# A gated attention and convolution layer on eight cores: seven convolution taps on VectorE in place of three, in the half of 1152 tokens

### What does this kernel compute?

```python
h = rms_norm(x, norm_pre_w[l], NORM_EPS)
proj = h @ w_in[l]
q, k, v, z_a, u_glu, z_c, ga, gc = jnp.split(proj, split_points, axis=-1)
# ... branch A: differential attention from q, k, v, gated with silu(z_a)
u = u_glu + b_glu[l]
u = u[..., :D_CONV] * jax.nn.sigmoid(u[..., D_CONV:])     # GLU, D_CONV = 1024
u = causal_depthwise_conv(u, w_dw[l], b_dw[l])            # 31 taps per channel
u = layer_norm(u, ln_g[l], ln_b[l], LN_EPS)
u = jax.nn.silu(u) * jax.nn.silu(z_c)
y_conv = u @ w_pw2[l] + b_pw2[l]
# ... merge: sigmoid(ga) * y_attn + sigmoid(gc) * y_conv, W_out, post-norm, residual
```

### What was edited?

In half 0, TensorE sums six groups of four taps in place of seven, and VectorE adds seven single taps in place of three. The tile of weights holds 56 columns of tap weights in place of 24, starting at column 192. Half 1 is untouched, and so are the order of the units and all tiles.

```diff
-        self.taps, self.nq = (3, 7) if half == 0 else (0, 8)
+        self.taps, self.nq = (7, 6) if half == 0 else (0, 8)
...
-    wtap = cw[:, 224:248].rearrange("p (c k) -> p c k", c=8)
+    wtap = cw[:, 192:248].rearrange("p (c k) -> p c k", c=8)
...
     if H.taps:
-        cw[:, 224:248] = inputs['w_dw'][0][0:3].reshape(3, 8, 128).transpose(2, 1, 0).reshape(128, 24)
+        cw[:, 192:248] = inputs['w_dw'][0][0:7].reshape(7, 8, 128).transpose(2, 1, 0).reshape(128, 56)
```

### What does the profiler show before the change?

How to read it: one execution, slowest core, us unless ns; L and a number is a source line. 1 busy time by engine, 2 the same in 40 slices (tenths; PEclk the granted TensorE clock), 3 DMA queues, 4 the chain that set the end, 5 groups by cost and what they waited for, 6 DMA issues and landing times.

```text
span 1105.0 us, 20839 instructions; the slowest of 8 cores (1094.3 to 1105.0 us)
## 1 busy us (share of the span) xinstructions
PE 1059.8 (96%) x7910; PEld 665.7 (60%) x7922; DVE 560.9 (51%) x1219; ACT 324.3 (29%) x519; POOL 125.4 (11%) x220
## 2 busy tenths in 40 slices
PE   3889999999999999999999999999999999999996
PEld 1556557886666677777666566666666666644443
DVE  4684675776557225677768433333333333305333
ACT  3661223332101156676664211111111111102111
POOL 1121010111011101111231011010101100000000
PEclk9999999999999999999999999999999999999998
DMA  9989677563666553330182270544718354065443
GB/s 193 271 134 168 124 130 153 104 115 83 133 126 120 94 116 61 61 83 23 38 140 40 39 114 15 101 68 86 123 31 153 58 95 77 1 191 171 153 152 137
DMA packets 50075, 118.06 MB, mean 107 GB/s; under 512 B 5552, under 2 KB 11952, under 8 KB 46640
## 3 DMA queue, kind: packets, MB, share of 16 engines
q0 software_dynamic: 27648, 62.93, 35.1%
q1 hardware_dynamic: 22320, 53.70, 16.3%
HBM read 162.94 MB, written 16.58 MB: 162 GB/s over the span
## 4 chain that ended last, share of the span: by engine, by line
PE 90%; DMA 3%; issue 2%; DVE 2%; ACT 2%; POOL 1%; DVEq 0%; ACTq 0%; POOLq 0%; SPq 0%
PE ps L1227 23%; PE ps L1034 11%; PE ps L1268 11%; PE ps L1074 7%; PE ps L1249 6%; PE ps L1236 6%; PE ps L1155 6%; PE ps L1113 5%; PE ps L1199 4%; PE ps L1188 3%; PE ps L1098 2%; PE ps L1168 2%; PE ps L1061 2%; DMA wring<-wp 2%; DMA r<-xf 1%
## 5 line engine op out<-in xcount | busy, mean ns | idle before, releaser
L1227 PE MATMUL ps<-hTo,wring 128*128 128x384 bf16 x1536 | 257.6, 326 | 0.0
L1227 PEld LDWEIGHTS ps<-hTo,wring 128*128 128x128 bf16 x1536 | 150.2, 98 | 98.9
L1871 POOL DMA_DIRECT2D wring<-wp x168 | 89.3, 546 | 629.6 <-PE ps L1227 235.5
L1441 ACT ACTIVATE zoz<-zoz 128x384 f32<-128x384 f32 x96 | 50.0, 523 | 308.6 <-DVE zoz L1807 308.6
L1034 PE MATMUL ps<-hTo,wring 128*128 128x384 bf16 x768 | 125.1, 326 | 0.0
L1807 DVE TENSOR_TENSOR zoz<-ps,R 128x384 f32<-128x384 f32 x96 | 53.4, 558 | 128.3 <-PE ps L1227 127.6
L1034 PEld LDWEIGHTS ps<-hTo,wring 128*128 128x128 bf16 x768 | 75.1, 98 | 49.8 <-issue 0.2
L1410 ACT ACTIVATE r<-ps 128x1024 bf16<-128x1024 f32 (+2 forms) x104 | 88.8, 907 | 32.2 <-PE ps L1168 32.2
L1074 PE MATMUL ps<-hTo,wring 128*128 128x384 bf16 x480 | 79.0, 326 | 0.0
L1810 DVE TENSOR_TENSOR zoz<-ps,zoz 128x384 f32<-128x384 f32 x48 | 26.8, 557 | 99.1 <-PE ps L1249 97.1
L1199 PE MATMUL ps<-hTo,wring 128*128 128x384 bf16 x384 | 73.1, 327 | 2.5 <-ACT both L1434 2.5
(11 more groups left out here) (145 smaller groups left out, 1182.0 us busy)
## 6 DMA issues: line engine op xcount, KB each, us to landing
wring<-wp POOLq DMA_DIRECT2D x176, 256.0 KB, 7.3
r<-usc SPq DMA_DIRECT2D x32, 295.2 KB, 6.5
hTo<-xr SPq DMA_DIRECT2D x9, 1024.0 KB, 6.7
r<-xf SPq DMA_DIRECT2D x10, 768.0 KB, 8.6
both<-wop POOLq DMA_DIRECT2D x4, 1024.0 KB, 15.8
zoz<-wop POOLq DMA_DIRECT2D x4, 1024.0 KB, 13.8
r<-wout POOLq DMA_DIRECT2D x4, 1024.0 KB, 20.4
wring<-wout POOLq DMA_DIRECT2D x4, 1024.0 KB, 11.8
```

The costliest lines, as they stand in the source:

```text
L1227: mm = eng.matmul(bank(b0 + k, n), lhsT=wv[:, dc, cs], rhs=M.hTo[:, dc, H.halo + c0:H.halo + c0 + n], start=(dc == 0), stop=(dc == 15))
L1871: eng.dma_start(out=M.wring[:, 4096 * slot + 1024 * c:4096 * slot + 1024 * (c + 1)], in_=io["wp"][k, :, 1024 * c:1024 * (c + 1)]).then_inc ...
```

### What were the times without the change?

| | |
|---|---|
| time, median of 3 | 1106.72 us (1106.72 to 1106.78) |
| profiled execution, its own time | 1106.56 us |
| its span (slowest core, core 0) | 1105.0 us |
| spans of the half 0 cores (0, 2, 4, 6) | 1105.0, 1103.7, 1103.4, 1101.4 us |
| spans of the half 1 cores (1, 3, 5, 7) | 1101.1, 1099.5, 1102.2, 1094.3 us |
| core 0, PE busy | 1059.8 us (96%) |
| core 0, DVE (VectorE) busy | 560.9 us (51%) |
| core 0, ACT (ScalarE) busy | 324.3 us (29%) |
| chain that ended last, share of PE | 90% |
| mean granted TensorE clock, core 0 | 0.994 |

### What happened to the run time?

New time over old: 1.032, so slower.

The change makes the kernel slower: 1143.05 us (median, 1142.89 to 1143.56) against 1106.75 us measured beside it, a ratio of 1.032 with a 95% interval of 1.031 to 1.034, so 36 us more. The predicted 1115.5 us had the sign and a quarter of the size.

A forecast was written before the change was run, and what follows sets the result against it. TensorE bounds core 0 before, VectorE until the last convolution after; 16.5 us of excess less 3.5 carried gives 13 us of waiting, against 4.2 saved: 8.8 us net, so 1115.5 us, range 1107.5 to 1122.

The forecast's parts named there:

- The change saves 4.2 us of TensorE work: Line 1098's convolutions on core 0: 96 of 672 matmuls go, at 0.043 us each, 0.52 us per convolution.
- VectorE gains 63 us and becomes the bound: Four taps for each of 24 token groups, 96 x 0.66 us; VectorE bounds until the last convolution.
- VectorE's cycles are longer than TensorE's by 16.5 us in all up to the last convolution: VectorE's excess over TensorE: 9 us over four GLU cycles, 7.5 us over three za cycles.
- carried lag: Part of VectorE's excess, up to the last convolution, that TensorE need not wait for: 3 to 4 us.
- the two dependences: Third token group waits for ScalarE's first copy, which follows squares waiting for earlier taps; little lag can be carried.
- Behind the last convolution the rest of the taps is hidden: After the last convolution, the remaining taps hide in some 26 us of other TensorE work.
- The 26 us of work: Other TensorE work after the last convolution, some 26 us, in which the remaining taps were to hide.
- 8.8 us predicted: Net loss on the half 0 cores: 13 us of TensorE waiting against 4.2 us saved.

### Why was the prediction wrong?

The main cause of the 36 us: the four added taps per token group give VectorE 69 us more work in a stretch of 143 us in which it had stood idle for 42.5 us. Its own instructions then fill 167 us from the first tap to the last sum, 24 us more than the whole stretch took before, so VectorE becomes the bound of the half 0 cores. Halving the added time (2.9 us per token group to 1.4 us), by two taps in place of four or by four short ones (32 columns in place of 384), brought the kernel from 1143.05 to 1110.55 and 1109.88 us; with none of the added taps it took 1104.20 us. Two things on top make the loss larger than VectorE's own list demands, and the two overlap: a ring of waits (10.9 us came back with a third PSUM bank for the convolution's sums) and TensorE's lower clock after long waits (7.1 us came back with the waits filled by unread matmuls).

A cycle, below, is the stretch from one convolution to the next: three GLU units or four `za` units of projections.

- *The change saves 4.2 us of TensorE work.* Nearly right: the trace shows 3.6 us (3.62 to 3.17 us per convolution), and with this half of the change alone (the added taps left out) the kernel went from 1106.83 to 1104.20 us, where the half 1 cores, untouched, stand as high as the others.
- *VectorE gains 63 us and becomes the bound.* Right in kind, a tenth too small: an added tap costs 0.72 us, not 0.66, so 69 us.
- *VectorE's cycles are longer than TensorE's by 16.5 us in all up to the last convolution; TensorE waits that, less 3 to 4 us of carried lag: 13 us.* This step failed. TensorE idled for 28.9 us. First, the excess was too small. The sum added the new taps to the busy time of cycles that still had gaps (19.1 to 21.9 us with GLU units, 19.6 us with `za` units); without a gap such cycles took VectorE 22.6 us and, with the third bank, 20.7 us. Put into the same sum these lengths give, as an estimate, up to 4 x 3.9 + 3 x 3.6 = 26 us in place of 16.5. Second, VectorE's excess is not all: VectorE also stood still itself. The prediction did name the two dependences, ScalarE's place behind VectorE and the third token group's wait for the copy of the first, but used them only as a limit on the lag. They close a ring. TensorE stood still for 9.17 us ahead of the fifth convolution's third group; when released, it needed that group and a whole `za` unit before ScalarE and VectorE had anything to go on with, and VectorE then idled for 6.62 us in its turn. From first tap to last sum VectorE idled for 14.8 us. With a third bank it idled for 4.1 us and the kernel took 1132.14 us, with TensorE still waiting for 24.2 us (busy for 162.8 of 187 us).
- *Behind the last convolution the rest of the taps is hidden.* Wrong, and so the lag that TensorE carries there is paid after all. There was other TensorE work, but its banks come free through ScalarE's list, where the squares of the last taps stand first: 4.20 us of waiting ahead of the first projection after the `za` units, and 10.74 us there when the ring was cut. The 26 us of work were no slack, as the lists behind it were coupled.
- *The clock.* It was not in the sum. The granted clock was 1.00 throughout this stage before, and a mean of 0.71 between 180 and 200 us after; the 24 matmuls of a third token group took 2.11 us behind long waits against 1.16 us, nearly twice as long, which is the lower of the two levels, 1.2 in place of 2.4 GHz. Over the stage it made 11.7 us of TensorE's time, and with unread matmuls in the waits the clock stayed at 1.00 and the kernel took 1135.99 us. The Trainium skill has this in "TensorE: Matmul & The Clock Gate", section "What's actually happening": the throttled state is the default, and activity releases it. The trace agrees: in this stage the clock fell only where TensorE had waited, and it stayed up where the waits were filled.

The forecast that VectorE would set the time held; the sum failed at the size of the wait. Even the kernel with the ring cut stayed 25 us over before, against 8.8 us predicted. Its trace says where: VectorE's last sum comes 27.7 us later than before, with only 4.1 us of idle time on the way, and from there to the LayerNorm's sums it takes 8.9 us against 10.3 before. So nearly all of the 25 us is the length of VectorE's own list. The low clock cost TensorE 3.4 us in two convolutions there, ahead of its wait of 10.74 us, and these did not set the end. No kernel was tried with both the third bank and filled waits, so how much the low clock behind TensorE's last wait (8.24 us for 32 matmuls in place of 5.36) still costs there stays open.

### What carries over to other kernels?

Before work is moved to an engine that looks half idle, compare the whole list of that engine with the time of the stage, by the starts of its instructions and not by busy time: here half of the move cost 6 us, and the other half 33. Where two engines wait for each other through a small number of buffers, the loss can be more than the excess of one, here 11 us more: follow one wait around until it comes back to the engine that caused it, and count every piece on the way, at the lower clock where TensorE has stood still for long. Other work behind the stage is slack only if its buffers come free without the late engine.

### What did the runs show of the hardware?

- A VectorE instruction on a twelfth of the columns costs half as much: 0.36 us from start to start for 32 columns, 0.72 us for 384, in the same dependent chain (the instructions last 0.253 and 0.617 us). The Trainium skill, "VectorE: DVE Perf Modes", section "The TRN2 errata — SBUF-src ops pay a fixed extra latency per instruction", says that such a latency is paid once per instruction however small the tile. The two numbers agree with it.
- Taps that each wait for the one before start 0.72 us apart at 0.617 us of duration. The last tap of a token group lasts as long, but the instruction behind it does not wait for it and starts 0.53 us after it (219.95 and 220.48 on core 6 of the change as made). Two tensor_tensor instructions on the same number of columns start 0.47 us apart at 0.55 us of duration. Here each link of a chain on one tile cost 0.19 us more than the same instruction with an independent one behind it.
- After a wait of 3.45 us ahead of a convolution (in the kernel with the third bank) its 72 matmuls took 4.80 us in place of 3.12; after one of 0.89 us, in the change as made, 24 of them still took 1.16 us. One and the same wait did not always end alike: after 2.47 us ahead of the first za unit its 32 matmuls took 5.32 us in the change as made and 3.65 us with the third bank.
